# FFN1's last group beside the projections of blocks 0 to 2, later norms split 6 to 2, and modulation by dot products on VectorE

**Profile.** One profiled execution on the slowest core, in us unless ns is written; L12 is line 12 of the kernel. 1 busy time (PEld: TensorE's weight loads), 2 busy tenths in 40 slices (PEclk: granted clock), 3 DMA queues, 4 the chain that ended last, 5 costly groups with the idle time before them and its releaser, 6 DMA issues.

```text
span 1543.2 us, 23259 instructions; the slowest of 8 cores (1537.7 to 1543.2 us)
## 1 busy us (share of the span) xinstructions
PE 1486.7 (96%) x8336; PEld 703.2 (46%) x8336; DVE 815.5 (53%) x1290; ACT 451.3 (29%) x630; POOL 119.4 (8%) x170
## 2 busy tenths in 40 slices
PE   2899999999999999999999999999999999999998
PEld 1344444444444444454564454444444444444443
DVE  2366344172272756678765568746453616162644
ACT  3470111101101036468855453523401010101010
POOL 1100100100001012200000000203000000000000
PEclk9999999999999999999999999999999999999999
DMA  9951433513515211430044363347132221211022
GB/s 204 243 102 28 76 69 55 99 25 69 96 28 102 48 41 38 123 60 15 1 93 86 56 130 63 69 82 116 28 55 53 44 42 16 47 28 28 1 110 109
DMA packets 24303, 107.13 MB, mean 69 GB/s; under 512 B 2816, under 2 KB 3072, under 8 KB 21760
## 3 DMA queue, kind: packets, MB, share of 16 engines
q0 software_dynamic: 21312, 75.67, 29.0%
q1 hardware_dynamic: 2880, 29.98, 5.6%
HBM read 168.71 MB, written 12.58 MB: 117 GB/s over the span
## 4 chain that ended last, share of the span: by engine, by line
PE 91%; DMA 3%; DVE 3%; issue 2%; ACT 1%; POOL 0%; DVEq 0%; ACTq 0%; POOLq 0%
PE ps L714 44%; PE ps L742 21%; PE ps L1081 7%; PE ps L887 4%; PE ps L1113 4%; PE ps L1094 3%; DMA arena<-w_ada 3%; PE ps L1027 2%; DVE arena L513 1%; PE ps L933 1%; PE ps L969 1%; PE ps L870 1%; DVE arena L519 1%; PE ps L563 1%; PE ps L609 1%
## 5 line engine op out<-in xcount | busy, mean ns | idle before, releaser
L714 PE MATMUL ps<-arena 128*128 128x512 bf16 x3152 | 694.4, 381 | 4.4 <-DVE arena L519 4.0
L507 ACT ACTIVATE arena<-ps 128x512 bf16<-128x512 f32 (+3 forms) x426 | 268.5, 652 | 946.3 <-PE ps L714 790.4
L714 PEld LDWEIGHTS ps<-arena 128*128 128x128 bf16 x3152 | 307.8, 98 | 376.3 <-issue 16.2
L519 DVE SCALAR_TENSOR_TENSOR arena<-ps,arena 128x512 f32<-128x512 f32 (+1 forms) x500 | 360.4, 748 | 73.6 <-ACT arena L507 22.6
L513 DVE TENSOR_TENSOR arena<-arena,ps 128x512 bf16<-128x512 bf16 x198 | 135.1, 687 | 486.8 <-PE ps L714 476.1
L742 PE MATMUL ps<-arena 128*128 128x512 bf16 x1584 | 345.0, 379 | 1.3 <-DVE arena L513 1.2
L742 PEld LDWEIGHTS ps<-arena 128*128 128x128 bf16 x1584 | 154.4, 98 | 188.3 <-issue 5.5
L513 DVE TENSOR_TENSOR arena<-arena 128x1024 f32<-128x1024 f32 (+8 forms) x228 | 173.6, 780 | 33.8 <-ACT arena L507 27.6
L1081 PE MATMUL ps<-arena 128*128 128x512 bf16 x512 | 116.3, 379 | 1.4 <-ACT arena L507 1.0
L507 ACT ACTIVATE arena<-arena 128x512 f32<-128x512 f32 (+2 forms) x86 | 89.3, 1053 | 35.2 <-DVE arena L519 20.8
L1081 PEld LDWEIGHTS ps<-arena 128*128 128x128 bf16 x512 | 49.1, 98 | 59.8 <-issue 2.4
(11 more groups left out here) (65 smaller groups left out, 516.6 us busy)
## 6 DMA issues: line engine op xcount, KB each, us to landing
arena<-w_ada POOLq DMA_DIRECT2D x36, 512.0 KB, 8.8
arena<-w_gate POOLq DMA_DIRECT2D x24, 512.0 KB, 8.5
arena<-w1i POOLq DMA_DIRECT2D x22, 512.0 KB, 6.5
arena<-w3i POOLq DMA_DIRECT2D x22, 512.0 KB, 5.3
arena<-x SPq DMA_DIRECT2D x5, 2048.0 KB, 15.5
outT<-arena SPq DMA_DIRECT2D x8, 1024.0 KB, 3.9
arena<-w1o POOLq DMA_DIRECT2D x10, 512.0 KB, 6.8
arena<-w_kqvu POOLq DMA_DIRECT2D x10, 512.0 KB, 7.6
```

Of the source, the lines that this page charges most:

```text
L507: return e.activation(out=o, in_=i, func=func, scale=scale)
L519: return e.scalar_tensor_tensor(out=out, in0=in0() if callable(in0) else in0, scalar=scalar, in1=in1() if callable(in1) else in1, op0=op0, ...
L714: ins = e.matmul(pst(t), lhsT=w[:, kt, :], rhs=hk(b, kt), start=(kt == 0), stop=(kt == 7))
```

**Old kernel.**

- time, median of 3: 1546.69 us
- profiled execution: time, span: 1544.76 us, 1543.2 us
- cores, span: 1537.7 to 1543.2 us
- cores, granted TensorE clock: 0.989 to 1.0
- TensorE busy: 1486.7 us, 96%
- VectorE busy: 815.5 us, 53%
- ScalarE busy: 451.3 us, 29%
- GpSimd busy: 119.4 us, 8%

**Computes.**

```python
mod = (silu(c) @ w_ada + b_ada)            # 9 rows of 1024: shift, scale, gate of three sub-layers
h = modulate(rms_norm(x, g_ffn1), sh1, sc1)
x = x + 0.5 * gt1 * swiglu(h, w_ffn1_in, w_ffn1_out)      # 1024 -> 2 x 2816 -> 1024
h = modulate(rms_norm(x, g_mix), sh2, sc2)
x = x + gt2 * token_mix(h, ...)   # q, k, v, pool and gates in one projection; banded attention
                                  # (8 heads of 64) and windowed means, gated, then W_o
h = modulate(rms_norm(x, g_ffn2), sh3, sc3)
x = x + 0.5 * gt3 * swiglu(h, w_ffn2_in, w_ffn2_out)
```

**Modification.**

- `ffn`: the modulation columns 24 to 71 no longer come from matmuls. For each, a row block of the transposed weights (128x1024, f32) is loaded by the SyncE queue, and VectorE multiplies it with SiLU(c), broadcast to all partitions, and sums it up (`ada_dot`). Three units of every four, from the 23rd on, are followed by one.
- The last group of FFN1 keeps its hidden tiles in buffers of their own for each block (`ACTL`), its weights in a ring of its own, and its blocks 2 to 4 have priorities among those of the projections.
- The tables of the attention bias come in four loads with two buffers, not in two loads with one.
- `norm_apply`: in the second and third norm six of the eight scale-and-shift operations are on ScalarE instead of three.
- The last block's second store is cut into pieces of 2, 1 and 1 tiles.
- The cost estimates of some operations, and all priorities, have new values.

```diff
-RAMPS = {"v0a": (6.86, 12.16), "k0a": (10.15, 11.87), "k0b": (10.76, 11.77), "v0b": (12.6, 12.7),
...
+RAMPS = {"nb": (6.61, 13.82), "f2": (-0.01, 1.88), "f3": (5.04, 8.02), "f4": (1.3, 10.69),
+         "v0a": (16.34, 20.05), "k0a": (12.93, 13.32), "k0b": (10.18, 13.53), "v0b": (12.43, 16.54),
+         "a0": (5.02, 11.48), "u0": (10.18, 20.6), "k3": (13.33, 13.57), "k4": (11.61, 26.2),
...
-    TABT = view(o_mrg, F32, (4 * TABW,))
+    ACTL = [view(o, BF16, (4, TB)) for o in (o_kt, o_kt + 4096, o_kt + 8192, o_mrg, o_mrg + 4096)]
+    SAL = [view(o_mrg + 8192 + 1024 * i, BF16, (TB,)) for i in range(3)]
+    TABT = [view(o, F32, (2 * TABW,)) for o in (o_mrg + 11264, o_x + 2 * 16384 + 8192)]
...
+             "p": [o_w + 4096 * i for i in range(5)],
+             "l": [o_expb, o_expb + 4096, o_att, o_att + 4096, o_qt + 4096, o_w + 5 * 4096],
...
+    def ada_dot(j, deps=()):
+        wt = ADS[j % 2]
+        S.op("sp", lambda e: e.dma_start(out=wt, in_=adat_d[j - 24]), writes=[wt], dma="d_ads%d" % (j % 2), nbytes=1 << 19,
+             deps=deps)
+        S.op("dve", lambda e: e.scalar_tensor_tensor(out=wt, in0=wt, scalar=1.0, in1=CCB, op0=ALU.mult, op1=ALU.mult,
+                                                     accum_out=MOD[:, j:j + 1]),
+             reads=[wt, CCB], writes=[wt, MOD[:, j:j + 1]], cost=1.22)
...
-                if kt in (1, 4, 7):
+                if kt in ((1, 4, 7) if sub == 0 else (0, 1, 3, 4, 6, 7)):
...
-            if ada_next[0] < 36 and n > 20 and n % 3 == 0:
-                c = ada_next[0]
-                ada_load(c, [uops[max(0, n - 7)]])
-                t = Tile()
-                ada_mm(c, t, c)
-                ada_out(t, c, 1)
+            if ada_next[0] < 72 and n > 22 and n % 4 != 0:
+                j = ada_next[0]
...
+                ada_dot(j, [uops[max(0, n - 4)]])
...
+                    pf = ramp(*RAMPS["f%d" % b], nk + 2) if lastg and first and b >= 2 else None
                     for jl in range(nk):
-                        unit(jl, b, wts[jl])
+                        if pf:
+                            S.prio = pf(jl)
+                        unit(jl, b, wts[jl], lastg)
...
-                            S.prio = 0.0 if b <= 2 else 9.0
+                            S.prio = 0.0 if b <= 2 else RAMPS["nb"][b - 3]
...
-                            for n in range(0, 8, 4):
...
+                            for n, w in ((0, 4), (4, 2), (6, 1), (7, 1)) if b == blocks[-1] else ((0, 4), (4, 4)):
...
```

More of the change, by code:

```diff
@@ L383, in build_nc @@
     cst_d = din("cst", [128, NCST])
-    ada_d = din("w_ada", [36, 128, 2048])
+    ada_d = din("w_ada", [12, 128, 2048])
+    adat_d = din("w_adat", [48, 128, 1024])
+    crow_d = din("crow", [128, 1024])
     w1i = din("w1i", [22, 128, 2048])
@@ L535, in hk, with ramp @@
         return H[:, b, kt, :]
+    def ramp(t0, t1, n):
+        return lambda i: t0 + (t1 - t0) * (i + 0.5) / n
     S.op("sp", lambda e: e.dma_start(out=CST, in_=cst_d), writes=[CST], dma="d_cst", nbytes=90112)
@@ L585, in der @@
                  reads=[src], writes=[dst])
+    ADS = [view(o_expb + 4096 * i, F32, (1024,)) for i in range(2)]
+    CCB = view(o_kq, BF16, (1024,))
+    def ada_dot(j, deps=()):
[5 more added lines that the diff above has]
+             reads=[wt, CCB], writes=[wt, MOD[:, j:j + 1]], cost=1.22)
     rk_pos = [0]
@@ L624, in norm_apply @@
             rb = bass.AP(rs.tensor, rs.offset, [list(rs.ap[0]), [0, 2], [1, TB]])
-            tt(tb, xp, rb, ALU.mult, [xp, rs], [tb], 1.1)
+            tt(tb, xp, rb, ALU.mult, [xp, rs], [tb], 1.22)
             for kt in (2 * kp, 2 * kp + 1):
@@ L633, in norm_apply @@
                         out=hk(b, kt), in0=ti, scalar1=s1, scalar2=s2, op0=ALU.mult, op1=ALU.add),
-                        reads=[ti, sc, sh], writes=[hk(b, kt)], cost=0.49)
+                        reads=[ti, sc, sh], writes=[hk(b, kt)], cost=0.6)
     def norm_early(b):
@@ L691, in ffn, with hid, unit @@
     def ffn(wi_d, wo_dd, sub, blocks, first):
-        ada_next = [12] if first else [36]
+        ada_next = [24] if first else [72]
         ucount = [0]
         uops = []
-        def unit(jl, b, wt):
+        def hid(jl, b, last):
+            return ACTL[b][:, jl, :] if last and first else ACTB[:, jl, b, :]
+        def unit(jl, b, wt, last=False):
             wa = wt[:, 0:1024].rearrange("p (k n) -> p k n", k=8)
@@ L716, in unit, with outp @@
                     S.op("pe", mm, reads=[wt, H[:, b, :, :]], writes=[t], cost=mmc(8, 512), also=[tb] if t is ta else (), stream="ab")
-            sa = SA[sa_pos[0] % 3]
+            sa = (SAL if last and first and b >= 2 else SA)[sa_pos[0] % 3]
             sa_pos[0] += 1
             act(sa, lambda: pst(ta), AF.Silu, reads=[ta], writes=[sa], cost=0.6, tset=SILU)
-            tt(ACTB[:, jl, b, :], sa, lambda: pst(tb), ALU.mult, [sa, tb], [ACTB[:, jl, b, :]], 0.69)
+            hd = hid(jl, b, last)
+            tt(hd, sa, lambda: pst(tb), ALU.mult, [sa, tb], [hd], 0.69)
             uops.append(S.ops[-1])
             n = ucount[0]
-            if ada_next[0] < 36 and n > 20 and n % 3 == 0:
-                c = ada_next[0]
-                ada_load(c, [uops[max(0, n - 7)]])
-                t = Tile()
-                ada_mm(c, t, c)
-                ada_out(t, c, 1)
+            if ada_next[0] < 72 and n > 22 and n % 4 != 0:
+                j = ada_next[0]
+                if j == 24:
+                    S.op("sp", lambda e: e.dma_start(out=ADS[1], in_=crow_d), writes=[ADS[1]], dma="d_ads1", nbytes=1 << 19,
+                         deps=[uops[10]])
+                    act(CCB, ADS[1], AF.Silu, reads=[ADS[1]], writes=[CCB], cost=1.0, tset=SILU)
+                ada_dot(j, [uops[max(0, n - 4)]])
                 ada_next[0] += 1
-                if ada_next[0] == 36:
+                if ada_next[0] == 72:
+                    lo, hi = 24, 72
+                    tt(MOD[:, lo:hi], MOD[:, lo:hi], CST[:, 8 + lo:8 + hi], ALU.add, [MOD[:, lo:hi], CST], [MOD[:, lo:hi]], 0.17)
                     for r in range(3, 9):
                         der(r)
-        def outp(b, nk, wos):
+        def outp(b, nk, wos, last=False):
+            hd = [hid(jl, b, last) for jl in range(nk)]
             for n in range(8):
@@ L741, in mm @@
                         c0 = (jl % 2) * 1024 + n * 128
-                        ins = e.matmul(pst(t), lhsT=wos[jl // 2][:, c0:c0 + 128], rhs=ACTB[:, jl, b, :],
+                        ins = e.matmul(pst(t), lhsT=wos[jl // 2][:, c0:c0 + 128], rhs=hd[jl],
                                        start=(jl == 0), stop=(jl == nk - 1))
                     return ins
-                S.op("pe", mm, reads=[w for w in wos] + [ACTB[:, jl, b, :] for jl in range(nk)], writes=[t],
+                S.op("pe", mm, reads=[w for w in wos] + hd + [DER[:, 3 * sub + 2, :]], writes=[t],
                      cost=mmc(nk, 512))
@@ L754, in ffn @@
             nk = GSIZES[g]
-            ring = "g" if not first else ("s" if g == 0 else "f")
+            ring = "g" if not first else ("s" if g == 0 else "l" if g == ng - 1 else "p" if g == ng - 2 else "f")
             bmajor = g == 0 or g == ng - 1
@@ L793, in ffn @@
                             norm(blocks[i + 1], 0)
+                    pf = ramp(*RAMPS["f%d" % b], nk + 2) if lastg and first and b >= 2 else None
                     for jl in range(nk):
-                        unit(jl, b, wts[jl])
+                        if pf:
+                            S.prio = pf(jl)
+                        unit(jl, b, wts[jl], lastg)
                     if lastg:
-                        outp(b, nk, wos)
+                        if pf:
+                            S.prio = pf(nk + 1)
+                        outp(b, nk, wos, lastg)
                         if first:
-                            S.prio = 0.0 if b <= 2 else 9.0
+                            S.prio = 0.0 if b <= 2 else RAMPS["nb"][b - 3]
                             norm(b, 1)
@@ L805, in ffn @@
                         if not first:
-                            for n in range(0, 8, 4):
-                                S.op("sp", lambda e, n=n, b=b: e.dma_start(out=outT[b - 1][:, n:n + 4, :],
-                                                                           in_=XB[:, b - 1, n:n + 4, :]),
-                                     reads=[XB[:, b - 1, n:n + 4, :]], dma="d_st", nbytes=1 << 20,
+                            for n, w in ((0, 4), (4, 2), (6, 1), (7, 1)) if b == blocks[-1] else ((0, 4), (4, 4)):
+                                S.op("sp", lambda e, n=n, w=w, b=b: e.dma_start(out=outT[b - 1][:, n:n + w, :],
+                                                                                in_=XB[:, b - 1, n:n + w, :]),
+                                     reads=[XB[:, b - 1, n:n + w, :]], dma="d_st", nbytes=w << 18,
                                      deps=[RELOAD[b]] if b in RELOAD else ())
@@ L843, in build_nc @@
     S.prio = 5.0
[L844 to L849, removed]
```

(19 more changed lines are left out.)

**Effect.** Run time went down by 0.64%.

The kernel after takes 1536.15 us (median of 4 runs, 1533.55 to 1537.52), beside 1546.4 us for the kernel before in the same comparison: ratio 0.9936, 95% interval 0.9921 to 0.9951. That is 10 us less. In a second comparison, on chip 5, the same kernel took 1530.75 us beside 1543.73 us: ratio 0.9915 (0.9897 to 0.9933), 13 us less. The other runs were made on chips 0 and 2; the chip of the first comparison is not on record. Executions in which the cores of one die were slowed are left out of all times here.

The account below looks back on a forecast made before the run. TensorE, busy 96% of the span, was taken to bound the kernel nearly everywhere. Terms: 9.8 + 6 + 0.5 + 1.5 = 17.8 us off 1546.7, so 1529 us, between 1519 and 1538.

Parts of the forecast that it names:

- Dots: Modulation: chunks 12 to 35 leave TensorE, 24 x 0.41 = 9.8 us; VectorE takes 48 dots of an estimated 1.3 us each.
- I expect nearly all of the 9.8 us to stay: Modulation: VectorE, 53% busy, absorbs 62 us of dots spread over four groups, so TensorE keeps nearly all 9.8 us.
- Mixer: From 600 us on: blocks 2 to 4 of the last group fill TensorE gaps beside the projections; 6 us of 15.8 regained.
- The attention's own gaps: Attention cannot start early, because its exponential tables take the place of the last group's weights; its TensorE gaps stay.
- The table switches: ScalarE, around the mixer: SiLU and exponentials now alternate, which costs it table switches; no separate size given.
- Norm split: Later norms: the six-of-eight split only shifts load between two engines that are both off the limit; 0 to 1 us.
- the way to a slower kernel: Delayed VectorE evictions and ScalarE table switches holding up PSUM cost TensorE some 22 us, ending at 1551 us; slower 0.04.
- Last store: Kernel's end: the last 1 MB store takes 3.9 us to land; cut to 256 KB at the last tile, 1.5 us less.

**Why the prediction was right in direction and range, and where its sum was off.**

The change was forecast to take 17.8 us off, to 1529 us (1519 to 1538). It took off 10.2 us in the first comparison (1536.15 us) and 13.0 us in a second one. So the size was over by 5 to 8 us, and the range was met by 2 us.

**The main cause.** The outcome has two parts. The 24 chunks of one-column matmuls left TensorE: at 0.41 us each 9.8 us, what the stretch of FFN1 that holds the dots gained when their loads were made small (372.4 to 362.6 us). And TensorE's idle time around the end of FFN1 and the mixer fell from 15.3 to 10.0 us on core 1. The kernel after with the chunks put back was 5 us faster than before (ratio 0.9967), the whole change 13 us (0.9915): there the dots carry some 8 us, all else 5.

**Dots, forecast 9.8 us.** The gross term was right: 9.8 us. "I expect nearly all of the 9.8 us to stay" was the step that failed in part: in the first comparison the stretch gained 6 to 9 us, by core. It was not VectorE's load, which the prediction weighed (dots of 1.3 us, measured 1.22): with every dot at full size but an eighth of its bytes loaded, TensorE's idle time there was at most 0.1 us, and 1.0 to 2.8 us (in the second comparison 0.3 to 4.3) with the full loads. A dot that waits for late weights holds the multiplies behind it in VectorE's queue, and TensorE waits for the PSUM bank that they free: once 5.30 us of VectorE's waiting became 1.27 us of TensorE's. With the dots put into the kernel before, its order held and their loads at other places, in the worst case right behind three weight loads, that cost 13.4 us and ate the whole gain.

**Mixer, forecast 6 us.** Right in size and place: on core 7 4.8 us more busy time between 600 and 700 us, 1.2 us in the 200 us behind it. The attention's own gaps stayed, as forecast. The table switches that the prediction expected on ScalarE, because SiLU and exponentials would alternate, did not come: 25 table loads of 1283 ns stand in the trace of either kernel. How much of the 6 us is the overlap of the last group and how much the new priorities is open: no run had one without the other.

**Norm split (six of eight scale-and-shift operations on ScalarE), forecast 0 to 1 us.** Right: undone with every instruction at its place the kernel kept its ratio (0.9922). Undone with the scheduler free, it took 1556.02 us, 11 us above the kernel before. The prediction named lost PSUM banks and table switches as the way to a slower kernel; what in fact made two of the variants slower was the order that the scheduler makes, by more idle time of TensorE and by the half clock that went with it (17.1 us at half clock with the split undone in a free order, none with the order held). The dots alone, put in without new priorities, made the kernel 4.3 us slower than before for this reason: FFN1 gained 9.3 us and the mixer lost 12.2 us.

**Last store, forecast 1.5 us.** Wrong: nothing. From the last matmul to the end it is 5.5 us in both kernels. The step that failed is that a quarter of the bytes lands sooner by itself. DMA issues of the last 15 us, before and after:

```profile
outT<-arena SPq DMA_DIRECT2D x2, 1024.0 KB, 3.9
```

```profile
outT<-arena SPq DMA_DIRECT2D x1, 1024.0 KB, 4.2
outT<-arena SPq DMA_DIRECT2D x1, 512.0 KB, 3.6
outT<-arena SPq DMA_DIRECT2D x2, 256.0 KB, 3.7
```

The last pieces take 3.7 us for a quarter of the bytes, and from the issue of the block's first store to the end it is 7.6 us in both (1535.60 to 1543.2, 1528.35 to 1535.9). Two things show in the DMA rows of core 7. The pieces overlap: the engines are busy without a pause from the first piece on, where the two stores of the kernel before leave one. And the stream ends with one engine of 16 at work (a DMA share of 0.06), for 0.6 us; below, the stretch in which the full stream ends and the one behind it:

```profile
1533.90:1534.50 0.60, 0.00 (x0) 0.00 (x0) 0.00 (x0) 0.00 (x0) 0.00 (x0) 0.85 0.77 294
1534.60:1535.20 0.60, 0.00 (x0) 0.00 (x0) 0.00 (x0) 0.00 (x0) 0.00 (x0) 0.50 0.06 24
```

With the same pieces, but the chunks or the three-of-eight split put back, the end took 4.7 to 5.1 us, 0.4 to 0.8 us less than before, and there the stream ends on all engines together (a share of 0.87 and 328 GB/s in the same place with the chunks put back). So the pieces can give part of the 1.5 us. Why one engine is late in the kernel after is not shown; the times at which its stores are issued differ (2.1 us from the first to the second, against 1.7).

**What the sum had no term for: the clock on cores 4 to 7.** In the first comparison cores 0 to 3 gained 12.0 to 15.2 us and cores 4 to 7 only 6.6 to 11.0. The slowest core, core 7, stood at 13/16 of the full clock for 43.1 us, and for 13.2 us in the kernel before: an estimated (43.1 - 13.2) x 3/16 = 5.6 us given back. Before unit 20 this core also had 3.4 us at half clock that it did not have in the kernel before, with TensorE busy. In the second comparison, where the 13/16 level did not show, cores 4 to 7 gained as much as the others and the time was 13 us below. That this level made the whole difference between 10 and 13 us is likely, not proved: nothing else was held equal between the two comparisons.

**What to carry to other kernels.**

- Price an operation moved to an in-order queue by what it waits for, not by its duration: here 48 dots of 1.2 us cost TensorE at most 0.1 us when their loads were small, 0.3 to 4.3 us as built, and 13 us with the loads at other places among the weight loads.
- Where a scheduler orders the work, an ablation that lets it schedule anew measures the order, not the part taken out. One line put back cost 24 us in a free order and nothing in a fixed one. Hold the order, or read the stages one by one, and count time at half clock beside idle time.
- Cutting the last store does not bring its landing down with its bytes: the pieces before it are still under way. Here it gave nothing, and 0.4 to 0.8 us in variants in which the DMA engines finished together.

**What the runs showed of the hardware.**

Granted TensorE clock had a third level between 1.2 and 2.4 GHz, 13/16 of full speed, on cores 4 to 7 in the first comparison alone, in spells of 3.7 to 9.1 us; the kernel after stood in it three times as long (43.1 against 13.2 us on core 7). In the second comparison, on chip 5, the same kernel did not. The Trainium skill, TensorE: Matmul & The Clock Gate, section Part 1: The HAM clock gate, describes such a level as a peak-current limiter of a die. The traces agree that the level is 13/16 and that it strikes one die, though not evenly: around the mixer all four cores have it alike (some 21.5 us), before 165 us cores 6 and 7 have 21.5 us of it and cores 4 and 5 7.3. They do not agree that an all-core kernel should count on it, since the seven later traces of this study, with TensorE busy 95 to 97% of the time on eight cores, never showed it, at a mean granted clock of 0.984 to 1.0 by core. Those seven are from chips 0, 2 and 5; whether the level goes by the chip, and what brings it on, is not shown here.
